# Spatial mixers with their memory heads and gating laid between the weight products; stick-breaking heads placed in pairs

**Profile.** One profiled execution on the slowest core, in us unless ns is written; L12 is line 12 of the kernel. 1 busy time (PEld: TensorE's weight loads), 2 busy tenths in 40 slices (PEclk: granted clock), 3 DMA queues, 4 the chain that ended last, 5 costly groups with the idle time before them and its releaser, 6 DMA issues.

```text
span 3431.3 us, 52094 instructions
## 1 busy us (share of the span) xinstructions
PE 3266.8 (95%) x19557; PEld 2850.0 (83%) x19557; DVE 1942.2 (57%) x2847; ACT 1627.9 (47%) x2440; POOL 206.6 (6%) x263
## 2 busy tenths in 40 slices
PE   6998999999999999999998999999989998999999
PEld 5977988977898978897977897778778877887797
DVE  5555656655555654655555656565456555555663
ACT  4444444445444435544443445554355446445552
POOL 1010001000001000101000102000000000002100
PEclk9998999999999999999998999999999999999999
DMA  6553555652555643455652554335534540555364
GB/s 206 180 180 111 187 188 176 196 159 87 172 185 177 193 158 110 154 187 175 196 199 94 181 194 151 127 129 184 176 114 160 189 160 0 172 184 166 117 206 150
DMA packets 409071, 551.69 MB, mean 161 GB/s; under 512 B 33937, under 2 KB 255201, under 8 KB 408897
## 3 DMA queue, kind: packets, MB, share of 16 engines
q1 hardware_dynamic: 405152, 536.10, 48.4%
q0 software_dynamic: 2912, 10.48, 0.9%
q10 hardware_dynamic: 832, 2.74, 0.2%
HBM read 548.15 MB, written 1.05 MB: 160 GB/s over the span
## 4 chain that ended last, share of the span: by engine, by line
PE 85%; DVE 9%; ACT 3%; issue 1%; DMA 1%; POOL 0%; SPq 0%; DVEq 0%; ACTq 0%
PE G L784 15%; PE G L788 15%; PE G L785 15%; PE G L885 11%; PE G L887 10%; PE G L886 10%; DVE ring_lo_sb L1851 3%; PE T L760 3%; PE G L1291 1%; PE O L1009 1%; PE S L981 1%; DVE act_hi_sb L1865 1%; ACT ring_hi_sb L1356 1%; DVE act_lo_sb L1875 1%; DVE x_sb L2033 0%
## 5 line engine op out<-in xcount | busy, mean ns | idle before, releaser
L1851 DVE TENSOR_TENSOR ring_lo_sb<-ring_sb,ring_hi_sb 128x1024 fp32r<-128x1024 f32 (+1 forms) x996 | 1203.4, 1226 | 640.1 <-ACT ring_hi_sb L1356 619.7
L1356 ACT ACTIVATE ring_hi_sb<-ring_sb 128x1024 fp32r<-128x1024 f32 (+1 forms) x1028 | 1057.8, 1044 | 745.1 <-DMA ring_sb<-ffn_w_down 223.9
L885 PE MATMUL G<-act_hi_sb,ring_hi_sb 128*128 128x256 f32 x3072 | 858.4, 279 | 0.0
L886 PE MATMUL G<-act_lo_sb,ring_hi_sb 128*128 128x256 f32 x3072 | 855.4, 278 | 0.0
L887 PE MATMUL G<-act_hi_sb,ring_lo_sb 128*128 128x256 f32 x3072 | 855.0, 278 | 0.0
L784 PE MATMUL G<-ring_hi_sb,hid_hi_sb 128*128 128x512 f32 x1456 | 582.9, 400 | 15.2 <-DVE hid_hi_sb L1884 5.8
L785 PE MATMUL G<-ring_lo_sb,hid_hi_sb 128*128 128x512 f32 x1456 | 578.8, 398 | 0.0
L885 PEld LDWEIGHTS G<-act_hi_sb,ring_hi_sb 128*128 128x128 f32 x3072 | 576.8, 188 | 0.0
L887 PEld LDWEIGHTS G<-act_hi_sb,ring_lo_sb 128*128 128x128 f32 x3072 | 576.7, 188 | 0.0
L886 PEld LDWEIGHTS G<-act_lo_sb,ring_hi_sb 128*128 128x128 f32 x3072 | 575.7, 187 | 0.0
L788 PE MATMUL G<-ring_hi_sb,hid_lo_sb 128*128 128x512 f32 x1312 | 519.2, 396 | 0.0
(11 more groups left out here) (248 smaller groups left out, 2654.1 us busy)
## 6 DMA issues: line engine op xcount, KB each, us to landing
ring_sb<-ffn_w_gate_up SPq DMA_DIRECT2D x704, 256.0 KB, 3.9
ring_sb<-ffn_w_down SPq DMA_DIRECT2D x352, 256.0 KB, 3.7
ring_sb<-mlp_w_up SPq DMA_DIRECT2D x256, 256.0 KB, 3.7
ring_sb<-mlp_w_down SPq DMA_DIRECT2D x256, 256.0 KB, 3.6
ring_sb<-a_w_in SPq DMA_DIRECT2D x48, 256.0 KB, 4.3
ring_sb<-sb_w_in SPq DMA_DIRECT2D x48, 256.0 KB, 4.4
ring_sb<-moba_w_in SPq DMA_DIRECT2D x48, 256.0 KB, 4.1
ring_sb<-w_mem_kv SPq DMA_DIRECT2D x32, 256.0 KB, 4.0
```

Source lines behind the costliest of these rows:

```text
L885: mm(dst, hi, act_hi[:, kt, :], start=(kt == 0 and f == 0), stop=False, skip_group_check=True)
L886: mm(dst, hi, act_lo[:, kt, :], start=False, stop=False, skip_group_check=True)
L1356: fn(ring_hi[:, s_, :, 0:w], ring[:, s_, :, 0:w], ACT.Copy).then_inc(hi_ready, 1)
L1851: v.tensor_tensor(ring_lo[:, s_, :, 0:w], ring[:, s_, :, 0:w], ring_hi[:, s_, :, 0:w], ALU.subtract).then_inc(lo_ready, 1)
```

**Old kernel.**

| | before |
|---|---|
| median of 3 runs | 3439.3 us |
| profiled execution: its own time, span | 3433.15 us, 3431.3 us |
| mean granted TensorE clock | 0.979 of full speed |
| TensorE matmul busy | 3266.8 us (95%) |
| VectorE, ScalarE busy | 1942.2 us (57%), 1627.9 us (47%) |
| first mixer: last input product starts, first output product starts | 277.95 us, 317.54 us |
| second mixer: the same | 1837.14 us, 1877.22 us |
| granted clock at 296 to 313 and 1860 to 1877 us | 0.50 |
| ScalarE table load for gelu, and for exp, in the second mixer | 1.28 us each |
| four score products at the higher clock | 1.10 to 1.13 us |

**Computes.**

```python
def memory_attention(q_mem, mem_n, w_mem_kv):      # 4 heads of 64, 256 memory rows
    k, v = jnp.split(mem_n @ w_mem_kv, 2, axis=-1)
    s = jnp.einsum('bqhd,bkhd->bhqk', q, k).astype(jnp.float32) * ATTN_SCALE
    p = jax.nn.softmax(s, axis=-1).astype(v.dtype)
    return jnp.einsum('bhqk,bkhd->bqhd', p, v).reshape(B, S, MEM_WIDTH)

def mixer_a(h, mem_n, w_mem_kv, w_in, spatial_w, spatial_b, v_norm_g, w_out):
    proj = h @ w_in                                 # 1024 -> 768 (u) + 768 (v) + 256 (q_mem)
    uv, q_mem = proj[..., :2 * MIX_WIDTH], proj[..., 2 * MIX_WIDTH:]
    u, v = jnp.split(jax.nn.gelu(uv), 2, axis=-1)
    v = layer_norm(v, v_norm_g).reshape(B, S // CHUNK, CHUNK, N_MIX_HEADS, HEAD_DIM)
    w_causal = spatial_w * jnp.tril(jnp.ones((CHUNK, CHUNK), spatial_w.dtype))
    mixed = jnp.einsum('gts,bcsgd->bctgd', w_causal, v) + spatial_b.T[None, None, :, :, None]
    gated = u * mixed.reshape(B, S, MIX_WIDTH)
    y = jnp.concatenate([gated, memory_attention(q_mem, mem_n, w_mem_kv)], axis=-1)
    return y @ w_out

def _stick_breaking_mixer(h, w_in, w_out):          # 8 heads of 128
    z = jnp.einsum('bqhd,bshd->bhqs', qc, k).astype(jnp.float32) * scale
    log_one_minus = jnp.where(mask, jax.nn.log_sigmoid(-z), 0.0)
    between = lax.cumsum(log_one_minus, axis=3, reverse=True) - log_one_minus
    a = jnp.where(mask, jnp.exp(jax.nn.log_sigmoid(z) + between), 0.0)
    o = jnp.einsum('bhqs,bshd->bqhd', a.astype(v.dtype), v)
    ...
```

**Modification.** The spatial mixer goes through `fused`. The columns of its input projection are taken in another order: v's first 512, then v's last 256 with the memory queries, then u's. ScalarE evacuates all four chunks from PSUM, through gelu (the memory queries as a copy). VectorE normalizes v in place after the second chunk. The memory heads run over steps 0 to 7 with the units of u's chunks between them; at step 8 come the spatial products, into S, O and a bank of T instead of G, the gating, and the first units of the output projection, whose K tiles are taken in the order 6, 7 (memory heads), 0 to 5 and whose transposes are made for two K tiles at a time. In the stick mixer the two heads of a pair are weighed into the two halves of O and copied out by one instruction. In `fused` the lead part (used by the stick mixer) evacuates t = 0 before splitting the next two units.

```diff
@@ -366,6 +366,10 @@
+        FUSED_CHUNKS["mix_a"] = [[(MIX, HALF)], [(MIX + HALF, HALF)], [(0, HALF)], [(HALF, MIX - HALF)]]
+        DEAL["mix_a"] = [("in", 2, LOWER, 0, 1), ("in", 2, UPPER, 2, 3), ("in", 3, LOWER, 4, 5), ("in", 3, UPPER, 6, 7),
+                         ("out", 0, BOTH, 8, 8), ("out", 1, BOTH, 9, 9), ("out", 2, BOTH, 10, 10), ("out", 3, BOTH, 10, 10)]
+        SPATIAL = MEM_HEADS + 4
         DEAL["stick"] = [("in", 2, BOTH, -1, -1), ("in", 3, BOTH, 0, 1), ("in", 4, BOTH, 2, 3), ("in", 5, BOTH, 4, 5),
@@ -386,16 +390,17 @@
         OUT_ORDER = {"mix_b": [2, 3, 0, 1], "mix_c": [6, 7, 0, 1, 2, 3, 4, 5], "nsa": IN_ORDER, "moba": IN_ORDER,
-                     "stick": IN_ORDER}
+                     "stick": IN_ORDER, "mix_a": [6, 7, 0, 1, 2, 3, 4, 5]}
         TURN_AT = {"mix_b": {12: 1, 20: 0}, "mix_c": {8: 3, 12: 0, 16: 1, 20: 2},
                    "nsa": {10: 0, 16: 1, 22: 2, 28: 3}, "moba": {6: 0, 8: 1, 10: 2, 12: 3},
-                   "stick": {3: 0, 5: 1, 7: 2, 10: 3}}
+                   "stick": {3: 0, 5: 1, 7: 2, 10: 3}, "mix_a": {7: 3, 8: 0, 9: 1, 11: 2}}
         PLACED = {"mix_b": {1: 8}, "mix_c": {3: 4, 0: 8, 1: 12, 2: 16}, "nsa": {0: 6, 1: 12, 2: 18, 3: 24},
-                  "moba": {0: 2, 1: 4, 2: 6, 3: 8}, "stick": {0: 2, 1: 4, 2: 6, 3: 8}}
-        LO_AT = {"mix_b": (mix_lo, 0), "mix_c": (mix_lo, 0), "nsa": (hid_hi, KT), "moba": (hid_hi, KT), "stick": (hid_hi, KT)}
+                  "moba": {0: 2, 1: 4, 2: 6, 3: 8}, "stick": {0: 2, 1: 4, 2: 6, 3: 8},
+                  "mix_a": {3: 4}}
+        LO_AT = {"mix_b": (mix_lo, 0), "mix_c": (mix_lo, 0), "nsa": (hid_hi, KT), "moba": (hid_hi, KT), "stick": (hid_hi, KT), "mix_a": (hid_hi, 14)}
         def steps_of(kind, n_heads):
-            return n_heads + (2 if kind == "stick" else 4)
+            return n_heads + {"stick": 2, "mix_a": 7}.get(kind, 4)
@@ -639,8 +644,9 @@
                 elif kind == "mix_a":
-                    linear(a["a_w_in"][arg[1]], A_IN)
-                    down(a["a_w_out"][arg[1]], KT)
+                    for chunk in FUSED_CHUNKS[kind]:
+                        pieces(a["a_w_in"][arg[1]], chunk)
+                    down(a["a_w_out"][arg[1]], KT, OUT_ORDER[kind])
                 elif kind == "mix_b":
@@ -680,7 +686,9 @@
             if kind == "mix_a":
-                return mem_heads(2 * MIX, MIX)
+                hs = mem_heads(2 * MIX, MIX)
+                hs[0]["taken"] = 2
+                return hs
             if kind == "mix_b":
@@ -1018,7 +1026,7 @@
                 nk, order = OUT_K[kind], OUT_ORDER[kind]
-                turned_qk, turned_p, turned_y, sums_at = [], [], {}, []
+                turned_qk, turned_p, turned_y, sums_at, spatial_at = [], [], {}, [], []
                 blocks, roped = NORMED.get(kind, []), c["head"]
@@ -1057,14 +1065,32 @@
                     pe.wait_ge(p_ready, base + h + 1)
-                    if base + h:
+                    if base + h and h % 2 == 0:
                         pe.wait_ge(o_taken, base + h)
-                    v_at = 2 * D + h * DH2
+                    v_at, o_at = 2 * D + h * DH2, h % 2 * DH2
                     for t, st, at in ((0, 0, 0), (1, 0, P), (1, 1, SEQ)):
                         flat = pr[:, h % 2, :, :].rearrange("p t n -> p (t n)")
-                        last = mm(O[:, t, 0:DH2], flat[:, at:at + P], proj[:, st, v_at:v_at + DH2], start=(st == 0),
-                                  stop=(st == t), skip_group_check=True)
-                    last.then_inc(o_full, 1)
+                        last = mm(O[:, t, o_at:o_at + DH2], flat[:, at:at + P], proj[:, st, v_at:v_at + DH2],
+                                  start=(st == 0), stop=(st == t), skip_group_check=True)
+                    if h % 2:
+                        last.then_inc(o_full, 2)
+                def spatial():
+                    prepared()
+                    pe.wait_ge(spat_ready, c.up("spat"))
+                    pe.wait_ge(s_taken, base + n_heads)
+                    pe.wait_ge(o_taken, base + n_heads)
+                    banks = [S[:, :, :].rearrange("p t n -> p (t n)"), O[:, :, :].rearrange("p t n -> p (t n)"), t_open(c["T"])]
+                    for i, bank in enumerate(banks):
+                        for j in range(4):
+                            g_ = 4 * i + j
+                            last = mm(bank[:, j * P:(j + 1) * P].rearrange("p (t d) -> p t d", t=TT), spat_w[:, g_, :],
+                                      proj[:, :, MIX + g_ * DH1:MIX + (g_ + 1) * DH1], start=(j == 0), stop=True,
+                                      skip_group_check=True)
+                        last.then_inc(t_full if i == 2 else mix_full, 1)
+                    spatial_at.append(c["T"])
+                    c.up("T")
@@ -1132,8 +1158,10 @@
                         return
-                    if kind == "mix_b" and grp == 0:
+                    if kind == "mix_b" and grp == 0 or kind == "mix_a" and grp < 2:
                         pe.wait_ge(mix_ready, c.up("mix"))
+                    elif kind == "mix_a" and grp == 2:
+                        copied(spatial_at[0])
                     else:
@@ -1227,6 +1255,8 @@
                         weigh(heads, step - 4, base, turned_p)
+                    if kind == "mix_a" and step == SPATIAL:
+                        spatial()
                     dense(cut[step])
@@ -1236,40 +1266,11 @@
-            def attention(heads):
...
             def prepared():
...
                 pe.wait_ge(keys_ready, c.up("keys"))
-            def mix_a():
-                linear(ACT_PAIR, A_IN)
-                prepared()
-                proj_complete()
-                for g in range(HEADS1):
-                    last = mm(gflat[:, g * P:(g + 1) * P].rearrange("p (t d) -> p t d", t=TT),
-                              spat_w[:, g, :], scratch_v[:, :, g * DH1:(g + 1) * DH1],
-                              start=True, stop=True, skip_group_check=True)
-                last.then_inc(mix_full, 1)
-                attention(plan("mix_a"))
-                mixer_out(KT)
@@ -1507,32 +1506,16 @@
-            def attention(heads):
...
             def fused(kind, hooks):
...
                 base, n_heads, limits = c["att"], len(heads), split_limits(kind)
-                ahead(n + RING + (0 if kind in NORMED else 2))
+                ahead(n + RING + (0 if kind in NORMED or kind == "mix_a" else 2))
                 if "lead" in hooks:
...
                 elif quanta(kind)[0]:
-                    ahead(n + 3 * CHUNK_UNITS + 1)
+                    ahead(n + 4 * CHUNK_UNITS)
                 def stick_part(step):
@@ -1623,18 +1608,31 @@
-            def gelus():
-                for cols in (slice(MIX, 2 * MIX), slice(0, MIX)):
-                    for t in range(TT):
-                        fn(proj[:, t, cols], proj[:, t, cols], ACT.Gelu_apprx_tanh).then_inc(gelu_ready, 1)
             def mix_a():
-                normed()
-                linear(A_IN, {2: gelus}, lead=2)
+                n, ch = c["unit"], c["chunk"]
+                def taken(d, t):
+                    if t == 0:
+                        act.wait_ge(first_done, ch + d + 1)
+                    else:
+                        act.wait_ge(unit_used, n + (d + 1) * CHUNK_UNITS)
+                    (at, w), = FUSED_CHUNKS["mix_a"][d]
+                    mem = MEMW if d == 1 else 0
+                    ins = fn(proj[:, t, at:at + w - mem], G[:, t, d % 2, 0:w - mem], ACT.Gelu_apprx_tanh)
+                    if mem:
+                        ins = fn(proj[:, t, at + w - mem:at + w], G[:, t, d % 2, w - mem:w], ACT.Copy)
+                    ins.then_inc(g_taken[t], 1)
+                def lead():
+                    for d, t in ((0, 0), (1, 0), (0, 1)):
+                        taken(d, t)
+                    ahead(n + RING + 2)
+                    taken(1, 1)
+                    ahead(n + RING + 3)
                 c.up("small_ready", TT)
-                attention(plan("mix_a"))
-                turn_out(KT)
+                hooks = {(step, "norms"): lambda d=d, t=t: taken(d, t)
+                         for step, d, t in ((1, 2, 0), (3, 2, 1), (5, 3, 0), (7, 3, 1))}
+                fused("mix_a", {"lead": lead, **hooks})
@@ -2111,28 +2094,34 @@
-                take(0, 0)
-                take(1, 0)
-                take(0, 1)
-                if ("chunk", 0) in hooks:
-                    hooks["chunk", 0]()
-                ahead(n + RING + 1)
-                take(1, 1)
-                ahead(n + RING + 2)
-                if ("chunk", 1) in hooks:
-                    hooks["chunk", 1]()
+                if evac is not None:
+                    take(0, 0)
+                    take(1, 0)
+                    take(0, 1)
+                    if ("chunk", 0) in hooks:
+                        hooks["chunk", 0]()
+                    ahead(n + RING + 1)
+                    take(1, 1)
+                    ahead(n + RING + 2)
+                    if ("chunk", 1) in hooks:
```

(75 more changed lines are left out.)

**Estimate beforehand.** TensorE was taken to bound the kernel, busy 95% of the span. Net 18.5 us a mixer, 37 us for both, plus 4 us in the stick stage made about 41 us: 3439.3 - 41 = 3398 us, range 3382 to 3415.

**Outcome.** The kernel now needs 1.5% less time.

The changed kernel takes 3388.01 us (median of 4 runs, 3380.43 to 3391.8) against 3437.78 us for the kernel before (4 runs): the ratio is 0.9853, 95% interval 0.9832 to 0.9874. That is 49.8 us less where 41 us were forecast; the time lies inside the forecast range of 3382 to 3415 us.

A forecast was written before the change was run, and what follows sets the result against it.

The forecast's parts named there:

- the gap: Each spatial mixer, 277.95 to 317.54 us and 1837.14 to 1877.22 us: TensorE without weight products, clock down to 0.50; 79.7 us together.
- The sum of the mixers: Both spatial mixers: net gain of 18.5 us each, 37 us for both.
- 17.5 us of work: One spatial mixer at full clock: transposes 6.1, spatial products 3.1, scores 4.4, weighted sums 3.9 us, of the 39.8 us.
- warm output products: Each spatial mixer: 1.3 us more gained because the output products start warm.
- new waits: Each spatial mixer: waits for ScalarE's gelu evacuation and VectorE's normalization take back an estimated 5 us.
- gelu, its table load and the norm chain: Spatial mixers: evacuation before the first head, table load 1.28 us; normalization, some 5.6 us, before the third chunk's splits.
- The table loads: Mixers: 1.28 us before the first head; rival with norm chain and splits: 31 us stalls, about 3450 us; slower 0.02.
- The stick stage: the term that missed: Stick stage: half of VectorE's copies out of O go, with most of TensorE's 5.2 us of waits; 4 us.

**Why the prediction was right, and where its terms were off.**

**The main cause.** The kernel is 49.8 us faster mainly because the four memory heads, the spatial products and the transposes of each spatial mixer now lie between weight products. Between the two profiled executions, 47.4 us apart, the two mixers give 37.0 us and the stick stage 9.9 us. With the weight products of u's columns taken out from between the heads again, and all else of the change kept, 28.2 of the mixers' 37.0 us came back and the kernel took 3406.8 us. The other 8.8 us were not traced to one part of the change. Before, TensorE spent 39.6 and 40.1 us between its last input and its first output product; its granted clock fell there to 0.50, the lower of its two levels. The Trainium skill describes the same two levels, 1.2 and 2.4 GHz, the lower one as the throttled state that activity releases ("TensorE: Matmul & The Clock Gate", section "What's actually happening"); the rows agree, with eight transposes at 1.97 us in the gap and 1.04 us outside.

**The sum of the mixers.** The forecast was 22.3 us a mixer from the gap (39.8 us less 17.5 us of work), 1.3 us for warm output products, less 5 us of new waits: about 18.5 us. Measured are 18.2 and 18.8 us. The estimate of 17.5 us for the same work at the higher clock also holds: the changed kernel's stretch from the first head to the first output product is 293.64 - 259.10 = 34.5 us, of which 48 input products at 0.233 us and 48 at 0.117 us are 16.8 us and the waits 1.3 + 0.3 us. That leaves 16.1 us, and the twelve transposes that come later add some 1.3 us. The 1.3 us for warm output products hold too: in the kernel before, the first six took 2.69 us from start to start, where 6 x 0.233 = 1.40 us is the pace of the later ones.

**The new waits: right in size, wrong in place.** The forecast put 5 us on gelu, its table load and the norm chain ahead of the third chunk. These cost 0.80 us ahead of the first head, where TensorE starts 0.1 us after ScalarE has evacuated the memory queries, and 1.3 us for low halves, which VectorE makes between the steps of the normalization, 2.1 us a mixer. No table load holds up these waits: the last high half that they need is done at 261.36 us and ScalarE's next load starts at 264.19 us, while VectorE works without a pause from 259.03 to 267.06 us. What cost more was not named. TensorE's three longest groups of waits in the first mixer of the changed kernel, and below them, from its timeline in the kernel before, two waits for low halves at the end of the same mixer:

```profile
PE T L768 <- ACT nrm_sb L1376: 2.8, 1, 2.8
PE G L792 <- DVE ring_lo_sb L1849: 1.3, 2, 0.9
PE T L768 <- issue: 0.8, 1, 0.8
```

```profile
348.99 0.47 PE L784 MATMUL G<-ring_hi_sb,act_hi_sb 128*128 128x512 f32 x1 [0.24 <-DVE ring_lo_sb L1851]
353.37 0.50 PE L784 MATMUL G<-ring_hi_sb,act_hi_sb 128*128 128x512 f32 x1 [1.35 <-DVE ring_lo_sb L1851]
```

Half of the output projection's eight units are now multiplied for both row tiles early, so that only 4 x 6 x 0.233 = 5.6 us of products are left for the second row tile behind the first one's last product, where 6 x 6 x 0.233 = 8.4 us were before. The chain that squares, scales, adds and normalizes the first tile's rows takes 8.6 us (312.4 to 321.04 us). TensorE waits 2.84 us for it at the end of each mixer and then runs 3.5 us at a mean clock of 0.55 (first mixer; 0.54 in the second). With the second tile's share of two of these units moved behind that point, the wait and the dip were gone, yet 2.2 and 1.5 us a mixer is all that it gave, as waits for low halves of 0.76 and 1.33 us took its place in the second mixer; the kernel took 3388.06 us, where the changed one takes 3388.01.

In the first mixer all new waits (0.80, 1.3, 0.28, 0.35 and 2.84 us) and the dip (1.1 us of busy time, 83.59 against 82.51 us in the kernel that doesn't have it) are 6.6 us, and the kernel before had 1.6 us of waits at the end of the mixer that are gone now, so that 5.0 us remain. That the forecast's 5 us met this was luck: 2.1 us come from what it named.

**The table loads.** ScalarE loads a table for gelu or exp seven times in the second mixer, where the kernel before does so twice. Its groups by line, 1785 to 1880 us of the changed kernel:

```profile
L1621 ACT ACT_TABLE_LOAD x4 | 5.1, 1283 | 0.1
L1498 ACT ACT_TABLE_LOAD x3 | 3.8, 1283 | 0.1
```

The Trainium skill advises to do all functions of one table set before switching ("ScalarE: Activation LUTs", section "Rules for kernel authors"). The change does the opposite, 6.4 us more of loads, and the trace shows no wait of TensorE behind one of them: each of its waits in the mixers has another cause (above). A likely reason, not tested by itself, is that every step between the heads has 1.4 to 2.8 us of weight products and that ScalarE is busy only 51 of 89 us. The same page of the Trainium skill puts 1283 ns on a load and about 1380 ns on a drain with it (section "What ACT_TABLE_LOAD costs"). The first figure is that of the rows; the second isn't seen here, as the timeline shows the function starting 0.01 to 0.02 us after its load, and the loads 0.01 to 0.02 us after the instruction before them:

```profile
1812.11 0.19 ACT L1498 ACTIVATION_READ_ACCUMULATOR work_sb<-work_sb,mx_sb 128x1 f32 x1
1812.31 1.28 ACT L1621 ACT_TABLE_LOAD   x1
1813.61 0.60 ACT L1621 ACTIVATE proj_sb<-G 128x512 f32<-128x512 f32 x1
1814.10 0.58 ACT L1349 ACTIVATE work_sb<-T 64x512 f32<-64x512 f32 x1
1814.70 1.28 ACT L1498 ACT_TABLE_LOAD   x1
1815.99 0.51 ACT L1498 ACTIVATE work_sb<-work_sb,mx_sb 128x256 f32<-128x256 f32 x1
```

**The stick stage: the term that missed.** It was put at 4 us, from TensorE's 5.2 us of waits for the copies out of O, and gave 9.9 us. The pairing alone is worth 6.0 us (the stage takes 122.36 us with all of its part of the change put back, 116.40 us with the pairing kept and only the lead put back, 112.03 us in the changed kernel). The other 4.4 us were left out of the sum: the changed lead evacuates one row tile before it splits the next two units, and a 2.6 us wait for a low half goes with it, around which the kernel before had a clock of 0.88:

```profile
2484.00:2498.00 14.00, 10.54 (x74) 10.06 (x73) 9.40 (x10) 7.16 (x8) 0.00 (x0) 0.88 0.38 128
```

The diff had the lines and the trace the wait; the forecast costed only the copies. With 9.9 us for this stage and 37.0 us for the mixers, 46.9 of the 47.4 us between the two profiled spans are told.

**What to carry to other kernels.**

A chain of small dependent steps on a warm TensorE costs twice: its latency, and the clock that falls meanwhile; here about 11.0 of 18.2 us a mixer were the clock. Deal independent weight products between the steps, and leave enough of them behind the last product that another engine's chain starts from: count that chain (here 8.6 us) against what is left (5.6 us). A wait removed at a stage's end is worth its length only if the engine that feeds the next stage is ahead too: of 2.84 us and a dip in the clock, 1.5 to 2.2 us were won.

**What the runs showed of the hardware.**

The same TensorE code runs at two paces, with no idle time and a granted clock of 1.00 in both. In the first feed-forward stage, untouched by the change, the kernel before issues 342 matmuls in 40 us (0.1170 us each):

```profile
80.00:120.00 40.00, 40.00 (x342) 40.00 (x341) 22.56 (x27) 19.04 (x25) 0.00 (x0) 1.00 0.65 201
```

and the changed kernel 355 (0.1127 us each):

```profile
80.00:120.00 40.00, 40.00 (x355) 40.00 (x354) 24.02 (x27) 19.84 (x27) 0.00 (x0) 1.00 0.67 207
```

Both paces occur within one execution. A later feed-forward stage of the changed kernel is back at the slower one:

```profile
882.34:922.34 40.00, 40.00 (x342) 40.00 (x341) 22.22 (x27) 18.92 (x25) 0.00 (x0) 1.00 0.66 201
```

These are products of 256 columns; those of 512 columns at the end of the stage don't show it (131 matmuls from 200 to 230 us in the kernel before, 130 in the changed one). The first feed-forward stage, from the transposes of its second row tile to the first ones of the mixer, takes 176.9 us in the kernel before and in the two kernels with the stick stage or its lead put back, and 173.1 to 173.5 us in the other three. In every kernel's profiled execution the later stages of this kind take about 173.5 or 176.9 us, and a longer kind 184.7 or 188.1 us, in a different pattern each time. Between the two executions compared in the section on the result two stages differ by 3.4 us one way and two the other, so the steps cancel. A kernel's times spread over 11 us (3380.43 to 3391.8 us), and a few such steps would make up a good part of that; this is the reason that a difference of 4 us is read from its own stage here and not from medians. What sets the pace of a stage stays open.

The clock can fall inside a stage that looks dense: behind the 2.84 us wait at the end of a spatial mixer its mean was 0.55 over the next 3.5 us.
